# Dealing the kept rows of the first sixteen up tiles over the partitions

**Profile.** How to read it: one execution, slowest core, us unless ns; L and a number is a source line. 1 busy time by engine, 2 the same in 40 slices (tenths; PEclk the granted TensorE clock), 3 DMA queues, 4 the chain that set the end, 5 groups by cost and what they waited for, 6 DMA issues and landing times.

```text
span 396.4 us, 5747 instructions; the slowest of 8 cores (394.7 to 396.4 us)
## 1 busy us (share of the span) xinstructions
PE 287.7 (73%) x1970; PEld 110.6 (28%) x1970; DVE 137.4 (35%) x223; ACT 118.7 (30%) x241; POOL 125.5 (32%) x141
## 2 busy tenths in 40 slices
PE   0698666878668586476355449888999899895685
PEld 0233222336223111042014212222222454542222
DVE  0600814500100021207035689999986100200001
ACT  2021101000500123011010275999897465200001
POOL 0000000024000000000684238898987676164000
PEclk9999998899855798758655557999999899996588
DMA  7999999999999999999999999999999999999991
GB/s 222 322 338 348 340 342 344 347 343 336 321 337 332 352 348 336 349 349 331 315 337 343 341 335 350 333 346 325 329 337 334 336 335 338 337 339 327 332 308 62
DMA packets 18927, 129.61 MB, mean 327 GB/s; under 512 B 2600, under 2 KB 2984, under 8 KB 3368
## 3 DMA queue, kind: packets, MB, share of 16 engines
q1 hardware_dynamic: 9074, 65.22, 48.5%
q0 software_dynamic: 9392, 63.26, 47.2%
q10 hardware_dynamic: 434, 0.76, 0.6%
HBM read 132.83 MB, written 0.26 MB: 336 GB/s over the span
## 4 chain that ended last, share of the span: by engine, by line
SPq 41%; PE 21%; DMA 17%; DVE 9%; issue 7%; ACT 3%; POOL 1%; POOLq 0%; DVEq 0%; ACTq 0%
SPq L314 38%; DMA ring<-in_weights 10%; DMA ring<-in_up,index 7%; PE ps L810 7%; DVE ring L1069 5%; PE ps L792 4%; PE ps L836 4%; ACT same L546 3%; SPq L318 2%; PE ps L839 1%; PE ps L821 1%; PE ps L661 1%; PE ps L795 1%; PE ps L771 1%; SPq L320 1%
## 5 line engine op out<-in xcount | busy, mean ns | idle before, releaser
L414 POOL DMA_INDIRECT ring<-in_down,index x32 | 49.4, 1544 | 119.2 <-DVE index L1054 101.9
L546 ACT ACTIVATE same<-ps,small 128x1024 f32<-128x1024 f32 (+7 forms) x80 | 76.5, 962 | 26.2 <-PE ps L792 19.7
L1069 DVE SCALAR_TENSOR_TENSOR ring<-ring,xrep 128x2048 f32<-128x2048 f32 x32 | 71.8, 2291 | 18.3 <-DMA ring<-in_down,index 18.1
L587 PE MATMUL ps<-ring,hg 128*64 128x512 f32 x192 | 50.5, 656 | 27.0 <-DMA ring<-in_weights 13.7
L810 PE MATMUL ps<-same,spread 128*32 128x512 f32 (+3 forms) x288 | 53.3, 591 | 3.4 <-DVE spread L1078 3.3
L410 POOL DMA_INDIRECT ring<-in_up,index_up x31 | 42.5, 1371 | 22.4 <-PE ps L839 10.8
L836 PE MATMUL ps<-ring,spread 128*32 128x384 f32 x248 | 37.3, 604 | 10.7 <-DMA ring<-in_up,index_up 10.4
L587 PE MATMUL ps<-ring,xg 128*32 128x512 f32 x128 | 24.5, 833 | 26.7 <-DMA ring<-in_weights 26.7
L792 PE MATMUL ps<-code 32*128 32x512 bf16 (+3 forms) x144 | 33.8, 386 | 9.6 <-ACT same L546 8.1
L587 PEld LDWEIGHTS ps<-ring,hg 128*64 128x64 f32 x192 | 14.5, 148 | 56.3 <-issue 56.2
L587 PE MATMUL ps<-ring,mix 128*32 128x512 f32 x128 | 22.0, 773 | 9.9 <-DMA ring<-in_weights 9.7
(11 more groups left out here) (173 smaller groups left out, 274.4 us busy)
## 6 DMA issues: line engine op xcount, KB each, us to landing
ring<-in_weights SPq DMA_DIRECT2D x60, 1024.0 KB, 33.5
pool_w<-in_pool_w SPq DMA_DIRECT2D x1, 1024.0 KB, 37.1
keys<-in_keys SPq DMA_DIRECT2D x1, 1024.0 KB, 33.5
hT<-in_hT ACTq DMA_DIRECT2D x1, 512.0 KB, 3.7
ring<-in_down,index POOLq DMA_INDIRECT x32, 30.0
ring<-in_up,index_up POOLq DMA_INDIRECT x31, 26.1
out<-out_sb SPq DMA_DIRECT2D x1, 192.0 KB, 2.1
vec<-in_vec ACTq DMA_DIRECT2D x1, 160.0 KB, 9.2
```

The lines of the kernel that those rows point to most:

```text
L414: nc.gpsimd.indirect_dma_start(rows[:, :], None, down_d, bass.IndirectOffsetOnAxis(ap=index[:, i:i + 1], axis=0)).then_inc(s_rows[load % R ...
L546: nc.scalar.activation(same[n % len(same)][:, lo - h * SPLIT:hi - h * SPLIT], seen.rearrange("p a c -> p (a c)")[:, lo - h * SPLIT:hi - h ...
L587: m = matmul(ps[part:part + width, bank, :], stationary[:, k0 + k, :], ring[c % RING][:, k * COLS:(k + 1) * COLS], start=(r == 0 and k * w ...
L1069: v_.scalar_tensor_tensor(out=rows, in0=rows, scalar=1.0, in1=xrep[:], op0=ALU.mult, op1=ALU.mult, accum_out=hidden[:, i:i + 1]).then_inc( ...
```

**Old kernel.**

| what | value |
|---|---|
| time, median of 3 runs | 398.65 us (398.1 to 398.79) |
| profiled execution, its own time | 398.0 us |
| its span on the slowest core | 396.4 us (the eight cores: 394.7 to 396.4) |
| moved by DMA on that core | 129.61 MB, mean 327 GB/s |
| busy share of PE, DVE, ACT, POOL | 73%, 35%, 30%, 32% |

**Task.**

```python
def block(args):
    xb, ib, gb = args
    u = jnp.take(down, ib, axis=0)
    hidden = jnp.einsum("rd,rhkd->rhk", xb, u)
    act = gb * jax.nn.gelu(hidden, approximate=False)
    v = jnp.take(up, ib, axis=0)
    return jnp.einsum("rhk,rhkd->rd", act, v)
...
h = rms_norm(h, final_norm_g)
return h[:, N_META:]
```

**Modification.** For up tiles 0 to 15, a kept slot no longer stays on its own partition. Its rank among the kept slots is computed on TensorE (products with a triangular matrix, a matrix of twos and the number of slots kept earlier); the rank selects a seat, a partition within the same tile, such that consecutive ranks fall in turn on 16 groups of 8 partitions (partitions 4c to 4c+3 and 32+4c to 32+4c+3, and the same from partition 64 on, for c from 0 to 7). A one-hot matrix `dealt` (128 by 128 for each tile) moves the indices, and later, in four batches, the merged weights. Seats without a kept slot get an index out of bounds. Tiles 16 to 31 stay in place. The making of indices goes from GpSimd to VectorE, between its dot products. The products of up tiles 0 to 26 take one 512-wide matmul per quarter in place of a 384-wide and a 128-wide one; ScalarE then copies the sum out and TensorE puts it back, split over two banks. The first product of an up tile stands one row of comparison later.

```diff
-UP_AFTER_ROW = {18 + i: i for i in range(9)}
+UP_AFTER_ROW = {19 + i: i for i in range(9)}
+DEALT = 4
+DEAL_AT_ROW = {18: 0, 22: 1, 26: 2}
+
+
+MARK_AFTER_DOT, PUT_AFTER_DOT, AIM_AFTER_DOT = {13: 0, 21: 1, 26: 2, 30: 3}, {17: 0, 24: 1, 28: 2}, {21: 0, 27: 1, 30: 2}
+RANK_AFTER, SEAT_AFTER = {24: 0, 39: 1, 51: 2}, {32: 0, 47: 1, 55: 2}
+WHOLE = 27
...
+
+        nc.gpsimd.iota(seat_of[:], [[16, 2], [128, 2], [2, 8], [32, 4]], base=1, channel_multiplier=0,
+                       allow_small_or_imprecise_dtypes=True).then_inc(seat_of_ready, 1)
...
-        def aim(b):
-
-            tiles = slice(BATCH * b, BATCH * (b + 1))
-            pool.wait_ge(same_kept, ROW_END[BATCH * (b + 1) - 1])
-            nc.gpsimd.tensor_tensor(later_2[:, tiles, :], later[:, tiles, 0:2], later[:, tiles, 2:4],
-                                    ALU.add).then_inc(index_up_step, 1)
-            pool.wait_ge(index_up_step, 5 * b + 1)
-            nc.gpsimd.tensor_tensor(skip[:, tiles], later_2[:, tiles, 0], later_2[:, tiles, 1],
-                                    ALU.add).then_inc(index_up_step, 1)
-            pool.wait_ge(index_up_step, 5 * b + 2)
-            nc.gpsimd.tensor_scalar(skip[:, tiles], skip[:, tiles], 1.0, float(EXPERTS), ALU.min,
...
-            pool.wait_ge(index_up_step, 5 * b + 3)
-            if b == 0:
...
-                                    ALU.add).then_inc(index_up_step, 1)
...
-            nc.gpsimd.tensor_copy(index_up[:, tiles], skip[:, tiles]).then_inc(index_up_step, 1)
-            pool.wait_ge(index_up_step, 5 * b + 5)
...
             load, quartered = CHUNKS + n, i - (TILES - QUARTERED)
             if not is_up and i % TOPK == 0:
                 pool.wait_ge(index_ready, i // TOPK + 1)
-            if is_up and i == 0:
-                nc.gpsimd.tensor_copy(index_f[:], index[:]).then_inc(index_f_ready, 1)
             if is_up and i % BATCH == 0:
-                aim(i // BATCH)
+                pool.wait_ge(index_up_ready, i // BATCH + 1)
...
         nc.scalar.activation(small[:, 17:18], ones[:, 0:1], ACT.Sqrt)
+        act.wait_ge(up_used, WHOLE)
+        nc.scalar.activation(sum_sb[:], ps[:, B_UP[0], :], ACT.Copy).then_inc(sum_kept, 1)
...
-            matmul(ps[quarter, B_UP[0], 0:HEAD], ident[:, 0:OWN], h1[:, b * COLS:b * COLS + HEAD], start=True, stop=False)
-            m = matmul(ps[quarter, B_UP[1], 0:PIECE], ident[:, 0:OWN], h1[:, b * COLS + HEAD:(b + 1) * COLS],
-                       start=True, stop=False)
+            m = matmul(ps[quarter, B_UP[0], :], ident[:, 0:OWN], h1[:, b * COLS:(b + 1) * COLS], start=True, stop=False)
...
+        def rank_batch(b):
+
+            pe.wait_ge(keep_ready, b + 1)
+            if b:
+                pe.wait_ge(counted, b)
+                pe.wait_ge(index_up_ready, b)
+            first, after = BATCH * b, BATCH * (b + 1)
+            matmul(ps[:, B_RANK, first:after], before[:], keep[:, first:after], start=True, stop=False)
+            for i in range(first, after - 1):
+                matmul(ps[:, B_RANK, i + 1:after], twos[:], keep[:, i:i + 1].broadcast_to((P, after - 1 - i)),
+                       start=False, stop=False)
+            matmul(ps[:, B_RANK, first:after], twos[:], kept_before[:, b:b + 1].broadcast_to((P, BATCH)),
+                   start=False, stop=True).then_inc(ranked_slots, 1)
+
+        def seat_batch(b):
+
+            pe.wait_ge(dealt_ready, b + 1)
+            if b == 0:
+                pe.wait_ge(index_f_ready, 1)
+            for i in range(BATCH * b, BATCH * (b + 1)):
+                m = matmul(ps[:, B_RANK, TILES + i:TILES + i + 1], dealt[:, i, :], index_f[:, i:i + 1], start=True,
+                           stop=True)
+            m.then_inc(seated, 1)
+
+        def deal_weights(b):
+
+            pe.wait_ge(extra_added, 1)
+            pe.wait_ge(dealt_ready, b + 1)
+            for i in range(BATCH * b, BATCH * (b + 1)):
+                m = matmul(ps[:, B_DEALT, i * OWN:(i + 1) * OWN], dealt[:, i, :], spread[:, i, :], start=True, stop=True)
+            m.then_inc(weights_dealt, 1)
+
+        def put_back():
+
+            pe.wait_ge(sum_kept, 1)
+            matmul(ps[:, B_UP[0], 0:HEAD], ident[:], sum_sb[:, 0:HEAD], start=True, stop=False)
+            matmul(ps[:, B_UP[1], 0:PIECE], ident[:], sum_sb[:, HEAD:COLS], start=True, stop=False)
...
         def apply(i):
 
-            pe.wait_ge(merged, i // HALF + 1)
+            pe.wait_ge(merged, min(i // BATCH, DEALT) + 1)
             wait_loaded(pe, up_load(i))
             rows = ring[up_load(i) % RING][:, :].rearrange("p (j b c) -> p b j c", j=PIECES, b=4)
+            if i < WHOLE:
+                for b in range(4):
+                    m = matmul(ps[b * OWN:(b + 1) * OWN, B_UP[0], :], spread[:, i, :], rows[:, b, :, :],
+                               start=False, stop=(i == WHOLE - 1))
+                m.then_inc(up_used, 1)
+                return
             for b in range(4):
...
+                if n == 0:
+                    rank_batch(3)
+                else:
+                    apply(9)
+                    apply(10)
                 turn(u, n)
+                if n == 0:
+                    seat_batch(3)
                 continue
...
+            if n in RANK_AFTER:
+                rank_batch(RANK_AFTER[n])
+            if n in SEAT_AFTER:
+                seat_batch(SEAT_AFTER[n])
+            if ROW_END[i] == n + 1 and i in DEAL_AT_ROW:
+                deal_weights(DEAL_AT_ROW[i])
+            if n + 1 == len(SAME):
+                deal_weights(3)
             if ROW_END[i] == n + 1 and i in UP_AFTER_ROW:
                 apply(UP_AFTER_ROW[i])
-        for i in range(len(UP_AFTER_ROW), TILES - 1):
+        for i in range(11, TILES - 1):
+            if i == WHOLE:
+                put_back()
             apply(i)
             if BUSY_FROM <= i <= BUSY_TO:
                 stay_busy()
-        pe.wait_ge(merged, 2)
+        pe.wait_ge(merged, DEALT + 1)
...
-        def find_last(half):
-
-            tiles = slice(HALF * half, HALF * (half + 1))
-            v_.tensor_reduce(total[:, tiles], later[:, tiles, :], AX.X, ALU.add).then_inc(keep_step, 1)
-            dve.wait_ge(keep_step, 2 * half + 1)
-            v_.tensor_scalar(keep[:, tiles], total[:, tiles], 0.0, None, ALU.is_equal).then_inc(keep_step, 1)
+        def mark(b):
+
+            tiles = slice(BATCH * b, BATCH * (b + 1))
+            if b:
+                with nc.allow_low_precision("whole numbers up to 12"):
+                    v_.tensor_reduce(kept_before[:, b:b + 1], keep[:, 0:BATCH * b], AX.X, ALU.add).then_inc(counted, 1)
+            dve.wait_ge(same_kept, ROW_END[BATCH * (b + 1) - 1])
+            v_.tensor_reduce(total[:, tiles], later[:, tiles, :], AX.X, ALU.add).then_inc(total_ready, 1)
+            dve.wait_ge(total_ready, b + 1)
+            v_.tensor_scalar(keep[:, tiles], total[:, tiles], 0.0, None, ALU.is_equal).then_inc(keep_ready, 1)
+
+        def put(b):
+
+            tiles = slice(BATCH * b, BATCH * (b + 1))
+            dve.wait_ge(ranked_slots, b + 1)
+            v_.tensor_copy(seat_u[:, tiles], ps[:, B_RANK, tiles]).then_inc(seat_step, 1)
+            dve.wait_ge(seat_step, 2 * b + 1)
+            v_.tensor_scalar(seat_u[:, tiles], seat_u[:, tiles], 2 * P - 1, None, ALU.bitwise_and).then_inc(seat_step, 1)
+            dve.wait_ge(seat_step, 2 * b + 2)
+            v_.tensor_tensor(dealt[:, tiles, :], bcast(seat_u[:, tiles], P),
+                             seat_of[:].rearrange("p (a c) -> p a c", a=1).broadcast_to((P, BATCH, P)),
+                             ALU.is_equal).then_inc(dealt_ready, 1)
+
+        def aim(b):
+
+            tiles = slice(BATCH * b, BATCH * (b + 1))
+            dve.wait_ge(seated, b + 1)
+            v_.tensor_scalar(index_up[:, tiles], ps[:, B_RANK, TILES + BATCH * b:TILES + BATCH * (b + 1)], float(EXPERTS),
+                             None, ALU.add).then_inc(index_up_ready, 1)
+
+        def aim_in_place(b):
+
+            tiles, late = slice(BATCH * b, BATCH * (b + 1)), slice(BATCH * b - HALF, BATCH * (b + 1) - HALF)
+            dve.wait_ge(same_kept, ROW_END[BATCH * (b + 1) - 1])
+            v_.tensor_reduce(total[:, tiles], later[:, tiles, :], AX.X, ALU.add).then_inc(total_ready, 1)
+            dve.wait_ge(total_ready, b + 1)
+            v_.tensor_scalar(skip[:, late], total[:, tiles], 1.0, float(EXPERTS), ALU.min, ALU.mult).then_inc(skip_ready, 1)
+            v_.tensor_scalar(keep_1[:, late], total[:, tiles], 0.0, None, ALU.is_equal).then_inc(keep_1_ready, 1)
+            dve.wait_ge(skip_ready, b - DEALT + 1)
+            v_.scalar_tensor_tensor(out=index_up[:, tiles], in0=skip[:, late], scalar=float(EXPERTS), in1=index_f[:, tiles],
+                                    op0=ALU.add, op1=ALU.add).then_inc(index_up_ready, 1)
...
-            dve.wait_ge(extra_added, half + 1)
-            dve.wait_ge(keep_step, 2 * half + 2)
```

(92 more changed lines are left out.)

**Estimate beforehand.** Transfers were taken to bound the kernel, with bytes unchanged; evening the engines' shares cuts the chance tail from 3.8 to 2.0 us, a gain of 1.8 us, with the middle work covered: 396.5 us, between 395.0 and 399.0.

**Outcome.** New time over old: 0.9958, so close to no change.

The changed kernel took 397.03 us (median of 5 runs, 396.2 to 397.49) against 398.49 us (398.1 to 398.79) before: 1.46 us less, a ratio of 0.9958 with the interval 0.9942 to 0.9974. It is faster by 0.4%, clear of the measurement's noise. The ratio is not the quotient of the two medians (0.9963): by it the gain is 1.7 us, by the medians 1.46. In the profiled executions the slowest core's span went from 396.4 to 394.6 us.

What follows compares the result with a forecast made beforehand.

Steps and rivals of the forecast that it cites:

- the bytes stay: Whole kernel: the same rows are left out, so only which DMA engine moves them changes.
- The work in the middle: New TensorE and VectorE work mid-kernel: first up gather a microsecond or two later, covered by the 26.1 us queue wait.
- the handshakes between VectorE and TensorE: Counter-case, mid-kernel: rank, seat and weights handshakes run engines dry 3 or 4 us; time 401 us; slower given 0.14.
- The size of the tail: Kernel end, from 382 us: engines running dry leave 3.4 us of all sixteen unused, about 4 us to last landing.
- the price of a row: Up gathers: a row takes one engine 8 KB / (327 GB/s / 16) = 0.40 us.
- the forecast gain: Kernel end: dealing tiles 0 to 15 gains 1.8 us on a typical core, a little more on the slowest.
- three quarters: Up tiles 0 to 15: they hold about this share of some 470 left-out rows.
- the worst engine: Kernel end: worst of sixteen is 9.6 rows behind the mean before (3.8 us), 4.9 with dealing (2.0 us).
- the random share of tiles 16 to 31: Undealt late tiles: 7.5 left-out rows per engine stay random, spread 2.8, worst 4.9 rows, 2.0 us.

**Why the forecast held, and where its sizes were off.**

**The cause.** The change took 398.49 us to 397.03 us (ratio 0.9958, 0.9942 to 0.9974) because the kept rows of the first sixteen up tiles now lie evenly over the sixteen groups of eight partitions, by all that the runs show one group for each DMA engine, so the engines run dry closer together at the end. Shown by a kernel that kept the whole change (ranks, one-hot products, indices on VectorE, 512-wide products) but put each slot back on its own partition: 398.51 us beside 398.73 for the kernel before, ratio 0.9991 (0.9975 to 1.0006). The gain went with the dealing alone. The last packet of a gather ended at 389.61 us before, 388.41 with the change and 389.59 with the slots put back (mean of the eight cores, one profiled execution each).

**What bounds the kernel.** The prediction said that transfers bound it and that the bytes stay. Right: the gathers moved 63.26 MB before and after, the DMA share is 0.99 or 1.00 from 260 to 340 us, and the last quarter's products wait for their landing in both kernels.

**The work in the middle is covered.** Right. The first up gather came 1.84 us later (279.26 for 277.42), the median from issue to landing fell from 26.1 to 21.4 us, and DMA kept moving 329 to 343 GB/s. The prediction feared that the handshakes between VectorE and TensorE would let the engines run dry for 3 or 4 us in the middle; that did not come. The kernel with all of the new work but each slot back on its own partition took 0.9991 of the time of the kernel before (0.9975 to 1.0006), so that the new work costs at most 0.24 us net. A second pair leaves the tenths open: with the left-out slots in one fixed even pattern in all 32 tiles, the kernel took 396.37 us without dealing and 396.34 with it, but against the kernel before beside each the ratios are 0.9948 and 0.9962 with overlapping intervals.

**The size of the tail.** The prediction turned row counts into time at 0.40 us a row, a sixteenth of the core's rate, and got 3.8 us for the uneven share of all tiles on a typical core, of which dealing would take 1.8 and leave 2.0. Measured: the start of the last quarter's products moved 1.18 us on the mean of the eight cores, 1.79 us on the slowest, and the time 1.46 us. The mis-sized term is the price of a row. With the left-out slots of all 32 tiles in a fixed even pattern (the same number in every group whatever the picks, so that the output misses some rows) and no dealing at all, the kernel before went from 398.73 to 396.37 us, ratio 0.9948 (0.9931 to 0.9964): all of the unevenness was worth about 2.1 us, not 3.8. Eight rows more than the mean on one group of partitions cost 1.14 us on the first group and 0.42 us on the last by the medians (1.4 and 1.1 by the ratios) and not the 3.2 us of eight rows at 0.40. With one group left with nothing to do at the end, the share fell to 0.90 to 0.93 but the core still moved 331 to 341 GB/s, so an engine that is behind gets more than a sixteenth as the others finish.

That the forecast gain came near all the same is partly luck: the whole tail was priced almost twice too high, and the dealt half of it turned out to be most of what even shares can bring, 1.46 to 1.7 us of 2.1, where the prediction gave it 1.8 of 3.8. The row counts themselves were about right: in tiles 16 to 31 a core leaves out 136 slots on the mean of 487, so the first sixteen tiles hold 0.72 of them, where the prediction said three quarters. A single heavy group doesn't explain the size either: 4.7 rows less on the worst engine (9.6 to 4.9) would give 0.7 us at 1.14 / 8 = 0.14 us a row. In the real case several engines are above the mean at once, and each core's worst differs; that was not tried, and the rest of the size stays open.

The Trainium skill, DMA: Bandwidth & Descriptors, section Specifications, puts the limit of HBM for one core at about 358 GB/s, below what sixteen engines at the rate it states for one could carry. By that rule the rate is held by the core's limit and not by an engine's; the traces agree as far as they go: 329 to 343 GB/s with sixteen engines busy, 331 to 341 with fifteen, both below that limit.

**What remains of the tail.** The prediction left 2.0 us of tail to the random share of tiles 16 to 31. That step failed: with the left-out slots there put in an exactly even pattern, the kernel took 397.15 us on one chip (ratio 0.9964) and 396.64 us on another (0.9954), no better than the change's 0.9958. The transfers themselves end hardly better: from 382 us to the last packet of a gather, 2.3 us of the sixteen engines' time, on their mean, were unused with the change and 2.2 and 2.1 with the pattern as well (3.5 in the kernel before; means of eight cores). In the slowest core of such a run the share still went 0.91, 0.57, 0.16 in the last three windows of 2 us. So by these traces most of the tail that is left is not the random share of these tiles; why engines with equal counts end apart stays open. Part of the missing gain is the pattern's own: it leaves out 8 slots fewer a core than the real picks, an estimated 0.2 us at 337 GB/s, and 16 of them in the last tile, where the real picks leave out 0 to 2, so that more rows must land up to tile 30. TensorE waited 0.54 to 1.93 us for tile 30, which lands as a whole, on all eight cores in both runs, and then needed some 2.7 us for the products of tiles 30 and 31; on six of the eight cores (four in the second run) it waited for no quarter of the last tile, where with the change alone every core did. How much of a really even late half would reach the time is not shown.

**The groups.** The seats take it that groups of eight partitions (four and four, 32 apart) go to one engine each. The Trainium skill, DMA: Bandwidth & Descriptors, section The descriptor swizzle, states just this assignment for a transfer of 1 MiB to 128 partitions. By it the dealing evens the engines, and the runs agree: dealing over these groups gained 1.46 us and undoing it lost all, and emptying one such group in tiles 16 to 31 left the share at 0.90 to 0.93, about 15/16 = 0.94. No row of the profile names the engine of a packet.

**What to carry to other kernels.**

When a kernel is bound by transfers from end to end, look at the DMA share in windows of 1 or 2 us before the end: a staircase (here 0.92, 0.81, 0.43, 0.14) means that the engines do not end together. Unequal shares are one cause, and placing the same rows more evenly then shortens it without moving a byte less; part of it can stay with equal shares, as here. Do not price the imbalance at one engine's share of the rate; the others give way, so part of it costs nothing. Test with a fixed, exactly even pattern what is to be gained before building: 2.1 us here for all tiles. Let the pattern leave out as much as the real data in each tile, the last ones above all, or it moves the end by itself. See also what is waited for at the very end: with the last tile split in quarters, the landing of the whole tile before it may be next.

**What was not expected of the hardware.**

- Fifteen DMA engines moved what sixteen did: 331 to 341 GB/s at a share of 0.90 to 0.93, against 337 at 1.00 earlier in the same run.
- At the end one engine is faster than its sixteenth. The last quarters' products started 0.63 us apart (388.93 and 389.56); a quarter is 8 rows of 2 KB, 16 KB for one engine, so about 26 GB/s, an estimate from these two rows, against 337 / 16 = 21 GB/s when all are busy.
- With equal counts of rows in every group the share of busy engines still fell over several microseconds (0.91, 0.57, 0.16 in windows of 2 us), so the engines did not end together.
- The same 8 extra rows cost 1.14 us on the first group of partitions and 0.42 us on the last by the medians. The intervals of the two ratios overlap, so that a difference between the groups is not shown, and its cause was not looked for.
